# Attention tails of a decoder step: one product for the new tokens, the second norm per task and half, output splits and stores moved

### What does this kernel compute?

```python
# NSA, new tokens: three branches (compressed, selected, window), each a softmax over cached keys and the new one
o_s = jnp.einsum('bqghn,bgqnd->bqghd', p_s.astype(v_g.dtype), v_g)
o_w = jnp.einsum('bqghk,bkgd->bqghd', p_w.astype(vw.dtype), vw)
return gates[..., 0:1] * o_c + gates[..., 1:2] * o_s + gates[..., 2:3] * o_w
...
# differential attention: two softmaxes, their difference, and a norm of each head's output
a = (p[:, :, :, 0] - lam * p[:, :, :, 1]).astype(v.dtype)
o = jnp.einsum('bgrqk,bkgd->bqgrd', a, v)
o = rms_norm(o, subln_g) * (1.0 - lam_init)
return o.reshape(B, T, DIFF_HEADS * 2 * HEAD_DIM) @ w_out
```

### Which lines change?

The four products of the new tokens' scores, one per key and value group, become one of 32 columns; so do the four turns of their probabilities and the four products with their values, for which the new values are first brought by four small transfers into a tile of 32 rows. The squares and sums of the second norm are taken as each task ends, its power and scaling by halves of the prompt's tokens. The splits of the first two output units in NSA move from rounds 0 and 2 to ahead of the loop and round 0. The stores of the new keys and values are issued ahead of page 4 in place of page 2, in both attention stages.

```diff
+        v_new = {"nsa": place("v_new_pair", [32, 2, HEAD], at=x_hi_at + 9856),
+                 "diff": place("v_new", [32, 1, P], at=x_hi_at + 10752)}
...
+                if s.kind == "diff" and norm % 2:
+                    for qt in range(2):
+                        pool.wait_ge(sub_var, qt + 1)
+                        nc.gpsimd.tensor_tensor(sub_r[:, 8 * qt:8 * qt + 8], sub_v[:, 8 * qt:8 * qt + 8], minus_half[:, 0:8],
+                                                ALU.pow).then_inc(sub_rs, 1)
                 if s.cache_units and norm % 2:
 
                     pool.wait_ge(at_scaled, task0[s.kind] + len(TASKS[s.kind]))
...
-                    pool.wait_ge(sub_var, 1)
-                    nc.gpsimd.tensor_tensor(sub_r, sub_v, minus_half[:, 0:16], ALU.pow).then_inc(sub_rs, 1)
...
+                    split_to(s.outs[0].unit0 + 1)
                     dve.wait_ge(cmp_scores, 1)
...
+                        dve.wait_ge(at_scaled, m + 1)
+                        o_new, o_sq = o_tok[:, qt, 256 * g:256 * g + 256], o_square[:, qt, 256 * g:256 * g + 256]
+                        step(V.tensor_tensor(o_sq, o_new, o_new, ALU.mult))
+                        step(V.tensor_reduce(sub_v[:, 8 * qt + 2 * g:8 * qt + 2 * g + 2],
+                                             o_sq.rearrange("p (h d) -> p h d", d=P), AX_X, ALU.add))
+                        if g == GROUPS - 1:
+                            half = sub_v[:, 8 * qt:8 * qt + 8]
+                            V.tensor_scalar(half, half, 1.0 / P, EPS, ALU.mult, ALU.add).then_inc(sub_var, 1)
                         return
...
+                def norm_half(qt):
+
+                    dve.wait_ge(sub_rs, qt + 1)
+                    half = o_tok[:, qt, :].rearrange("p (h d) -> p h d", d=P)
+                    V.tensor_tensor(half, half, sub_r[:, 8 * qt:8 * qt + 8].unsqueeze(2).broadcast_to([P, 8, P]),
+                                    ALU.mult).then_inc(o_normed, 1)
...
-                    if kind == "nsa" and n in (0, 2):
-                        split_to(s.outs[0].unit0 + 1 + n // 2)
+                    if kind == "nsa" and n == 0:
+                        split_to(s.outs[0].unit0 + 2)
...
+                    if kind == "diff" and n == len(tasks) - 1:
+                        norm_half(0)
...
                         .then_inc(dec_probs, 1)
+                    if kind == "diff":
+                        norm_half(1)
                     dve.wait_ge(dec_turned, r0 + k + 1)
...
-                        V.tensor_copy(ptn_dec[:, k % 2, :, :].rearrange("p a b -> p (a b)"), ps[0:DEC, 4, :])\
-                            .then_inc(dec_copied, 1)
+                        V.tensor_copy(ptn_dec[:, k % 2, :], ps[0:32, 4, 0:P]).then_inc(dec_copied, 1)
...
-                    heads = lambda t: t.rearrange("p q (h d) -> p (q h) d", d=P)
-                    step(V.tensor_tensor(o_square[:, :, :], o_tok[:, :, :], o_tok[:, :, :], ALU.mult))
-                    step(V.tensor_reduce(sub_v, heads(o_square[:, :, :]), AX_X, ALU.add))
-                    V.tensor_scalar(sub_v, sub_v, 1.0 / P, EPS, ALU.mult, ALU.add).then_inc(sub_var, 1)
-                    dve.wait_ge(sub_rs, 1)
-                    V.tensor_tensor(heads(o_tok[:, :, :]), heads(o_tok[:, :, :]),
-                                    sub_r.unsqueeze(2).broadcast_to([P, 16, P]), ALU.mult).then_inc(o_normed, 1)
-
+                    prompt_low()
                     copy_rows()
...
                     V.tensor_scalar(s_mx[0][0:64, :], ps[0:64, 6, 0:1], EPS, None, ALU.add).then_inc(sub_var, 1)
-                    prompt_low()
...
-                    for g in range(GROUPS):
-                        MM(ps[:, bank, 256 + DEC * g:256 + DEC * g + DEC], q_dec[0:kd, :], kv_t[0:kd, new_tile(g), SEQ:T],
-                           start=False, stop=False, skip_group_check=True)
+                    MM(ps[:, bank, 256:288], q_dec[0:kd, :], new_keys, start=False, stop=False, skip_group_check=True)
...
-                        for g in range(GROUPS):
-                            mm = TR(ps[0:DEC, 4, P * g:P * g + P], p_dec[:, k, 256 + DEC * g:256 + DEC * g + DEC], ident[:, :])
+                        mm = TR(ps[0:32, 4, 0:P], p_dec[:, k, 256:288], ident[:, :])
...
-                    for g in range(GROUPS):
-                        MM(ps[:, 5, 0:d], ptn_dec[:, k % 2, g, :], kv_sample[:, v0 + vstep * g:v0 + vstep * g + d],
-                           start=(g == 0 and k == 0), stop=False, skip_group_check=True)
+                    if br == 0:
+                        pe.wait_ge(v_new_loaded, 16 * GROUPS * (s.attend + 1))
+                    MM(ps[:, 5, 0:d], ptn_dec[:, k % 2, :], v_new[kind][:, br, :], start=(k == 0), stop=False,
+                       skip_group_check=True)
...
-                    page_scores(0, 7, lambda g: 2 * g)
+                    page_scores(0, 7, new_tiles[:, :, 0, :])
+                    turn_prompt(0)
                     turn_probs(0)
+                    turn_prompt(1)
                     round_values(0, 0, lambda b, kt, g: homes["diff"][b // 4][:, b % 4, kt, g, :])
-                    pe.wait_ge(o_normed, 1)
-                    turn_prompt()
                     turn_rows()
...
+                for g in range(GROUPS):
+                    new = kv[:, g, 192:384].rearrange("b (k d) -> b k d", d=HEAD)[:, 0:3:2, :] if kind == "nsa" else \
+                        kv[:, g:g + 1, 128:256]
+                    sp.dma_start(v_new[kind][DEC * g:DEC * g + DEC, :, :], new).then_inc(v_new_loaded, 16)
...
-                        if b == 2:
+                        if b == RING:
                             store_tokens(s)
```

More of the change, by code:

```diff
@@ L271, in trunk_kernel @@
         pt_dec = place("pt_dec", [P, 2, P], at=dec + 3456)
-        ptn_dec = place("ptn_dec", [DEC, 2, GROUPS, P], at=dec + 5504)
+        ptn_dec = place("ptn_dec", [32, 2, P], at=dec + 5504)
+        v_new = {"nsa": place("v_new_pair", [32, 2, HEAD], at=x_hi_at + 9856),
+                 "diff": place("v_new", [32, 1, P], at=x_hi_at + 10752)}
         vc_dec = place("vc_dec", [P, 2, HEAD], at=dec + 9600)
@@ L342, in trunk_kernel @@
         sums_kept = sem("sums_kept")
+        v_new_loaded = sem("v_new_loaded")
         keys_odd = sem("keys_odd")
@@ L603, in _ @@
                 if s.kind == "diff" and norm % 2:
-                    pool.wait_ge(sub_var, 1)
-                    nc.gpsimd.tensor_tensor(sub_r, sub_v, minus_half[:, 0:16], ALU.pow).then_inc(sub_rs, 1)
-                    pool.wait_ge(sub_var, 2)
+                    pool.wait_ge(sub_var, 3)
                     nc.gpsimd.tensor_tensor(s_nmx[0][0:64, :], s_mx[0][0:64, :], minus_half[0:64, 0:1], ALU.pow)\
@@ L1652, in attend, with page_scores @@
                 r0, rounds = round0[kind], ROUNDS[kind]
-                def page_scores(k, bank, new_tile):
+                per_group = KV_TILES[kind] // GROUPS
+                new_tiles = kv_t[0:kd, 0:KV_TILES[kind], SEQ:T].rearrange("p (g k) t -> p g k t", k=per_group)
+                def page_scores(k, bank, new_keys):
                     if kind == "nsa":
@@ L1701, in turn_rows, with turn_prompt @@
                     TR(ps[0:d, 5, 0:P], o_rows[:, 0:d], ident[:, :]).then_inc(dec_back, 1)
[L1703 to L1709, removed]
+                def turn_prompt(qt):
+                    pe.wait_ge(o_normed, qt + 1)
+                    for c in range(NC):
+                        col = 256 * (c % 2) + P * qt
+                        mm = TR(ps[:, c // 2, col:col + P], o_tok[:, qt, P * c:P * c + P], ident[:, :])
+                    if qt == 1:
+                        mm.then_inc(z_turned, 1)
                 if kind == "nsa":
@@ L1718, in attend @@
                        start=False, stop=True, skip_group_check=True).then_inc(dec_scores, 1)
-                    page_scores(0, 5, lambda g: 3 * g + 1)
-                    page_scores(1, 6, lambda g: 3 * g + 2)
+                    page_scores(0, 5, new_tiles[:, :, 1, :])
+                    page_scores(1, 6, new_tiles[:, :, 2, :])
                     turn_probs(0)
@@ L1740, in attend @@
                     MM(ps[0:64, 6, 0:1], o_dec[:, 0:64], mean_col[:, 1:2], start=True, stop=True).then_inc(sub_stats, 1)
-                    pe.wait_ge(sub_rs, 2)
+                    pe.wait_ge(sub_rs, 3)
                     MM(ps[:, 6, 64:128], s_nmx[0][0:64, :].broadcast_to([64, P]), ident[0:64, 0:64], start=True, stop=True)\
```

### What did one profiled run look like?

How to read it: one execution, slowest core, us unless ns; L and a number is a source line. 1 busy time by engine, 2 the same in 40 slices (tenths; PEclk the granted TensorE clock), 3 DMA queues, 4 the chain that set the end, 5 groups by cost and what they waited for, 6 DMA issues and landing times.

```text
span 2241.5 us, 41918 instructions
## 1 busy us (share of the span) xinstructions
PE 2162.0 (96%) x17539; PEld 2076.4 (93%) x17539; DVE 1421.6 (63%) x1626; ACT 947.1 (42%) x1125; POOL 151.8 (7%) x166
## 2 busy tenths in 40 slices
PE   7999999999999989899999999879999999999997
PEld 6999999999999955799999999779999999999997
DVE  5774877655774568376657655447665765787653
ACT  4443444444443435253444344534434443434432
POOL 3000110001000110010010001001001000101000
PEclk9999999999999989799999999989999999999999
DMA  6555445554555443345545554524553555354550
GB/s 216 187 173 184 150 153 188 174 179 153 189 171 186 146 157 131 133 148 184 189 137 188 187 182 166 180 77 151 187 197 125 190 183 206 115 191 159 178 200 27
DMA packets 286122, 370.77 MB, mean 165 GB/s; under 512 B 12248, under 2 KB 212361, under 8 KB 285925
## 3 DMA queue, kind: packets, MB, share of 16 engines
q1 hardware_dynamic: 285034, 367.27, 49.5%
q10 hardware_dynamic: 954, 1.57, 0.2%
HBM read 364.87 MB, written 8.11 MB: 166 GB/s over the span
## 4 chain that ended last, share of the span: by engine, by line
PE 77%; issue 11%; DVE 8%; ACT 3%; POOL 1%; POOLq 0%; DVEq 0%; ACTq 0%
PE ps L1378 23%; PE ps L1380 23%; PE ps L1379 23%; DVE y L1352 2%; DVE x L1358 1%; DVE w_low_ring L847 1%; PE ps L1602 1%; ACT w_high_ring L628 1%; PE ps L1386 1%; POOL rs L612 1%; PE ps L1535 1%; ACT probs L707 1%; PE ps L1557 1%; PE ps L1396 1%; DVE probs L1115 1%
## 5 line engine op out<-in xcount | busy, mean ns | idle before, releaser
L847 DVE TENSOR_TENSOR w_low_ring<-wstage,w_high_ring 128x2048 fp32r<-128x2048 f32 x332 | 728.6, 2229 | 263.9 <-ACT w_high_ring L628 184.3
L1378 PE MATMUL ps<-x_hi,w_high_ring 128*128 128x264 f32 x3112 | 889.5, 286 | 5.3 <-DVE w_low_ring L847 4.8
L1380 PE MATMUL ps<-x_hi,w_low_ring 128*128 128x264 f32 x3112 | 885.4, 284 | 0.0
L1379 PE MATMUL ps<-x_lo,w_high_ring 128*128 128x264 f32 x3112 | 884.4, 284 | 0.0
L1378 PEld LDWEIGHTS ps<-x_hi,w_high_ring 128*128 128x128 f32 x3112 | 587.0, 189 | 7.0 <-issue 6.2
L1379 PEld LDWEIGHTS ps<-x_lo,w_high_ring 128*128 128x128 f32 x3112 | 588.5, 189 | 0.0
L1380 PEld LDWEIGHTS ps<-x_hi,w_low_ring 128*128 128x128 f32 x3112 | 587.5, 189 | 0.0
L1378 PE MATMUL ps<-h_hi,w_high_ring 128*128 128x264 f32 x1664 | 475.4, 286 | 4.1 <-issue 4.1
L1380 PE MATMUL ps<-h_hi,w_low_ring 128*128 128x264 f32 x1664 | 475.5, 286 | 0.0
L1379 PE MATMUL ps<-h_lo,w_high_ring 128*128 128x264 f32 x1664 | 474.3, 285 | 0.0
L628 ACT ACTIVATE w_high_ring<-wstage 128x2048 fp32r<-128x2048 f32 (+2 forms) x172 | 306.9, 1815 | 299.6 <-PE ps L1380 284.7
(11 more groups left out here) (287 smaller groups left out, 1770.2 us busy)
## 6 DMA issues: line engine op xcount, KB each, us to landing
wstage<-in_ffn_w_in_dram SPq DMA_DIRECT2D x352, 512.0 KB, 5.0
wstage<-in_ffn_w_out_dram SPq DMA_DIRECT2D x160, 512.0 KB, 4.8
wstage<-in_conv_w_in_dram SPq DMA_DIRECT2D x48, 512.0 KB, 5.0
wstage<-in_nsa_w_in_dram SPq DMA_DIRECT2D x20, 512.0 KB, 4.8
wstage<-in_ffn_w_out_dram SPq DMA_DIRECT2D x32, 256.0 KB, 3.4
wstage<-in_conv_w_out_dram SPq DMA_DIRECT2D x16, 512.0 KB, 4.4
wstage<-in_cache_nsa_dram SPq DMA_DIRECT2D x16, 512.0 KB, 5.3
wstage<-in_diff_w_in_dram SPq DMA_DIRECT2D x16, 512.0 KB, 5.3
```

The lines of the kernel that those rows point to most:

```text
L847: V.tensor_tensor(w_low_ring[:, u % RING, 0:n, 0:cols], wstage[:, stage_of["w", u] % RING, 0:n, 0:cols], w_high_ring[:, u % RING, 0:n, 0:c ...
L1378: MM(out, wh, hi, start=first, stop=False)
L1379: MM(out, wh, lo, start=False, stop=False)
L1380: return MM(out, wl, hi, start=False, stop=last)
```

### How long did it take before?

| What | us |
|---|---|
| time, median of three | 2239.43 |
| the profiled execution's own time / its span | 2243.22 / 2241.5 |
| TensorE busy | 2162.0 (96%) |
| VectorE / ScalarE / GpSimd busy | 1421.6 / 947.1 / 151.8 |
| VectorE idle before the compressed scores ahead of the first loop | 2.94 |
| first tail: last task added to output product started | 906.93 to 936.41 |
| second tail: last task added to output product started | 1468.55 to 1491.97 |

### What was expected?

TensorE was taken to bound the kernel nearly everywhere except the two attention stages, where it waits. Gains of 8, 6 and 6 us sum to 20 us off 2239.4, giving 2219 us, between 2212 and 2228.

### Did it help?

New time over old: 0.9935, so faster.

The kernel became faster: 2226.39 us (median of five runs, 2224.08 to 2228.9) against 2239.1 us for the kernel before in the same comparison, 12.7 us less by the medians. The measured ratio is 0.9935, 95% interval 0.9922 to 0.9948, which is about 14.6 us less; the ratio of the medians, 0.9943, lies within that interval. The profiled execution took 2224.42 us (span 2222.7), 18.8 us less than the profiled one of before. The times of either kernel spread over some 5 us, and this pair of executions lies further apart than the medians.

The account below looks back on a forecast made before the run.

Parts of the forecast that it names:

- Page waits, 8 us: First attention loop: earlier splits and later stores bring pages 2 and 3 before they are wanted, 8 us of 18.2 gained.
- small wait for page 4: First attention loop: stores and four small transfers now stand ahead of page 4, which may be a little late.
- the stores' new place: First attention loop: pages 2 and 3 land in time also since the stores no longer stand ahead of them.
- Products of the new tokens, 6 us: First tail: one product in place of four leaves about a quarter; with shorter turns and copies about 6 us.
- The norm, 6 us: Second tail: the norm's one block of 9.7 us goes by task and half into the loop, counted as 6 us.
- into a loop that ScalarE paces: Second attention stage: the norm's work, taken by task and half, goes into a loop whose pace ScalarE sets.
- the zeroing's new place: Second tail: the zeroing of the wide tile now waits behind the second power on GpSimd; no separate size given.
- The products with cached values: Second tail: value products, hidden behind the norm so far, then set the end; no separate size given.
- way to the other side: Stores and small transfers hold page 4 onward by 15 us and more, second tail gains nothing: about 2246 us; slower 0.02.

### Why was the prediction right in direction and range, and where its sum was too large?

The forecast was 2219 us, 20 us less, from three terms: 8 us for page waits in the first attention loop, 6 us for the new tokens' products in its tail, 6 us for the norm in the second stage. The kernel took 2226.4 us, a ratio of 0.9935 to the kernel before, or 14.6 us less (12.7 by the medians). That is 1.6 us inside the upper end of the stated range of 2212 to 2228, and two of the five runs lie beyond it.

**Main cause: TensorE's first attention stage, in two parts.** The first is the earlier splits of two output units, which free the ring slots that pages 2 and 3 wait for: TensorE's waits for page keys fell from 6.8 to 1.7 us. With the splits and the stores back in their old places the loop took 105.8 us instead of 98.8, and the kernel 0.9956 of the time before instead of 0.9935. The second is one product in place of four for the new tokens: with four put back the stage's tail took 26.3 us instead of 21.1, and the kernel 0.9954 of the time before. By the ratios either part is worth somewhat over 4 us of the 14.6. The intervals of these ratios overlap (0.9941 to 0.9971 and 0.9938 to 0.997 against 0.9922 to 0.9948), so it is the traces, 7.0 and 5.2 us, that show the two parts clearly; the second part's worth in the time could be less.

**Page waits, 8 us: right in mechanism, near in size partly by luck.** The chain of waits showed 18.2 us of "issue" before two pages' keys, and the forecast took 8 of them: some 5 as ordinary work that such pieces hide, the rest for a small wait for page 4. Both were off, in opposite directions: TensorE stood still for 6.8 us, so 11.4 of the 18.2 were work, and the wait for page 4 was 1.7 us. What made up for it goes with the clock, as far as the traces show: with splits and stores put back, the granted clock was 0.50 for 5.0 us behind each of two waits, and 3.4 us more of waiting went with a loop 7.0 us longer. Like against like, the loop gave 7.0 us in one pair of traces, and less in two others in which the changed loop came out 0.8 and 2.5 us longer. The forecast credited the stores' new place as well. That part failed: with only the stores put back ahead of page 2 the loop took 97.6 us, no longer than the changed kernel's. Stores, two page loads and four small transfers share one queue, and moving the stores moved the late page from 2 to 4, whose keys came 12 us after page 3's.

**Products of the new tokens, 6 us: right in mechanism and near in size.** Scores went from 1.80 to 0.56 us and values from 1.90 to 0.61, as a quarter plus a little. The direct comparison gives 5.2 us. The trace pair shows 8.4 us, of which 3.2 came also with four products in place: it is the granted clock, which in that trace too had risen by the second block of cached values (1.97 us against 3.59). No run shows it to be a gain of the one product; it counts as luck. TensorE's rows by stretch (length, busy us and count of TensorE, of its weight loads, of VectorE, ScalarE and GpSimd, then the granted clock as a share, DMA share, GB/s), before:

```profile
920.00:925.00 5.00, 3.79 (x18) 2.91 (x17) 3.17 (x9) 0.00 (x0) 0.00 (x0) 0.50 0.00 0
925.00:930.00 5.00, 5.00 (x136) 4.71 (x136) 2.65 (x7) 0.00 (x0) 0.00 (x0) 0.50 0.01 3
930.00:935.00 5.00, 4.57 (x134) 4.24 (x133) 0.23 (x1) 0.00 (x0) 0.00 (x0) 0.57 0.01 3
```

and after:

```profile
910.00:915.00 5.00, 4.81 (x133) 4.29 (x133) 3.79 (x10) 0.00 (x0) 0.00 (x0) 0.50 0.10 35
915.00:920.00 5.00, 3.35 (x144) 2.74 (x137) 0.88 (x4) 0.86 (x2) 0.00 (x0) 0.90 0.01 3
920.00:925.00 5.00, 5.00 (x42) 5.00 (x42) 3.77 (x2) 3.00 (x2) 0.00 (x0) 1.00 0.10 12
```

Before, the engine stayed at 1.2 GHz (0.50) through nearly all of the value products; after, it was at 2.4 GHz from about half way, and 128 of those products took 2.04 us instead of 3.59. There is one trace of the kernel before, so how typical its late rise is stays open.

**The norm, 6 us: the step that failed.** The forecast put the squares, sums and first scaling "into a loop that ScalarE paces", as if VectorE had room there, and the rest off the chain. The second stage gave 1.7 us in the trace pair, and with the norm alone put back as one block it took 72.3 us instead of 70.5: the move is worth about 2 us, or up to 3.4 against another trace with the same second stage. Its tail became shorter by 4.8 us of the 9.7 that the norm's parts had taken; the loop ahead of it became longer by 3.1 us. Two things that the forecast had at nothing cost most:

- The first half's scaling (1.22 us) stands in VectorE's order ahead of the last task's mixing. The loop took 51.8 us instead of 48.7; with that scaling moved behind the mixing it took 49.1. The delay itself is 1.1 to 1.4 us; the other 1.6 us is TensorE at the lower clock in the last round, which came in some executions of the same code and not in others. With the scaling moved so, the whole second stage took 66.8 us in one execution, 5.5 less than with the norm as one block, of which 0.9 us is the clock in the products with cached values. So most of the forecast's 6 us was within reach, and lost by the place of one operation in VectorE's order and the clock that fell there.
- GpSimd's zeroing of the wide tile, now behind the second power, runs beside VectorE's scaling of the new tokens' probabilities, which then took 2.05 us instead of 0.37 and ended 0.15 us after the zeroing; this is a loss within the tail. With the zeroing ahead of the power that scaling took 0.37 us, and the next scaling that met the zeroing, of only 8 columns, 1.16 us instead of 0.17. The forecast named the zeroing's new place, but as a wait for the tile, not as a stop for VectorE. The Trainium skill, page SBUF — State Buffer, section "Who interferes with whom", says that a scaling (tensor_scalar) can share a port pair with GpSimd that one of them holds for a whole instruction, and that a product of two tensors contends only with GpSimd's reads. The trace agrees: a product of a tile with itself, issued 0.03 us ahead of the zeroing, which reads nothing, took its usual 0.43 us beside it, and the zeroing its usual 2.02.

The products with cached values, which the norm had hidden, set the end now as the forecast said: 5.06 us on the chain, at the lower clock (0.50) for the first 2.8 of them.

So the sum was too large mainly by the norm's shortfall, about 4 us; put back one at a time, the three parts are worth 7.0, 5.2 and 1.8 us in the traces, 14.0 in all. The times show less than the one pair of traces (14.6 against 18.8 us): 2.6 us of that pair come from the clock ahead of the first loop, in products that the change doesn't touch, 3.2 from the clock in the first tail, and executions of one and the same code differed by up to 2.6 us in the first loop and 1.6 us in the second. The forecast's way to the other side, 2246 us with page 4 and those after it held by 15 us and no gain from the norm, comes out only if the products' 6 us are left out; with them it is about 2240. TensorE waited 1.7 us for page 4.

### What carries over to other kernels?

Count a page wait from the compute engine's own list of waits, not from the "issue" pieces on the chain: 18.2 us there were 6.8 us of idle time. Then look at the granted clock behind the wait, which can cost as much again: 3.4 us less waiting went with a loop 7.0 us shorter here. When a late load waits for a ring slot, look for the one small operation that frees the slot and move that to where its engine is idle; reordering other entries of the queue only chose which page was late. Work moved from a tail into a loop must stand behind the loop's own chain in the engine's order, and a GpSimd operation placed beside VectorE's scalings should be checked for what it stops.

### What did the runs show of the hardware that was not expected?

- A GpSimd zeroing of 2.02 us held VectorE scalings (tensor_scalar) until it ended: 288 columns took 2.05 us instead of 0.37, 8 columns 1.16 us instead of 0.17, each ending within 0.15 us of the zeroing. Scalings of a single column were not held. This is the zeroing of the same tile in the kernel before, with the scaling that ran within it in 0.15 us, as long as elsewhere:

```profile
1469.04 2.02 POOL L599 MEMSET pt_wide_a<- 128x2304 f32 x1 [87.45 <-DVE o_tok L1134]
...
1470.65 0.15 DVE L1222 TENSOR_SCALAR small<-small 128x1 f32<-128x1 f32 x1
```

- Keeping TensorE busy did not raise its clock at once: from 925 to 930 us of the kernel before it was busy for all 5.00 us with 136 products, and the granted clock was 0.50 throughout. The Trainium skill, page TensorE: Matmul & The Clock Gate, section "Part 1: The HAM clock gate", says that the moment of the rise varies from run to run. The first tail agrees: in six traces with the same code there, the first 128 products with cached values took 3.57 us in three and 2.81 to 2.97 in three, as the clock rose later or sooner.
- The four small transfers of the new values cost the queue 2.97 us, 0.74 each on average, and without them page 4's keys came 2.2 us earlier.
